# Projection chunks of the second mixer on crossing 64-row parts of the array, with turns and a score job between the crossings

**Trace summary.** How to read it: one execution, slowest core, us unless ns; L and a number is a source line. 1 busy time by engine, 2 the same in 40 slices (tenths; PEclk the granted TensorE clock), 3 DMA queues, 4 the chain that set the end, 5 groups by cost and what they waited for, 6 DMA issues and landing times.

```text
span 640.7 us, 11235 instructions
## 1 busy us (share of the span) xinstructions
PE 628.3 (98%) x4659; PEld 525.1 (82%) x4659; DVE 397.6 (62%) x512; ACT 310.9 (49%) x442; POOL 22.9 (4%) x68
## 2 busy tenths in 40 slices
PE   9999999999999999999999999999999999999995
PEld 6877766688888888888878888768889999999984
DVE  5895788867654444445688655777674544444446
ACT  6582589834544333343443454784364333344420
POOL 4000000001000000000000000000100000000002
PEclk9999999999999999999999999999999999999999
DMA  8993420036555555555534653323566555555501
GB/s 304 420 358 126 163 102 2 25 112 239 216 201 195 197 197 198 197 197 197 197 132 141 253 197 131 132 83 116 197 258 215 189 184 187 175 186 191 193 0 67
DMA packets 18878, 113.30 MB, mean 177 GB/s; under 512 B 2832, under 2 KB 3344, under 8 KB 6288
## 3 DMA queue, kind: packets, MB, share of 16 engines
q1 hardware_dynamic: 16672, 102.65, 44.3%
q10 hardware_dynamic: 1008, 5.77, 2.3%
q0 software_dynamic: 1152, 4.19, 1.9%
HBM read 111.56 MB, written 1.05 MB: 176 GB/s over the span
## 4 chain that ended last, share of the span: by engine, by line
PE 91%; DVE 5%; ACT 2%; issue 1%; DVEq 0%; ACTq 0%
PE ps L1498 27%; PE ps L1510 14%; PE ps L1147 12%; PE ps L1149 12%; PE ps L1148 12%; PE ps L1239 2%; PE ps L1371 2%; ACT arena L611 2%; DVE arena L959 1%; DVE neg_max L943 1%; PE ps L1229 1%; PE ps L1311 1%; PE ps L1182 1%; PE ps L1405 1%; PE ps L1190 1%
## 5 line engine op out<-in xcount | busy, mean ns | idle before, releaser
L768 DVE TENSOR_TENSOR w_lo<-raw,w_hi 128x2048 fp32r<-128x2048 f32 (+2 forms) x102 | 220.4, 2168 | 155.2 <-ACT w_hi L479 154.3
L479 ACT ACTIVATE w_hi<-raw 128x2048 fp32r<-128x2048 f32 (+2 forms) x102 | 185.1, 1818 | 166.6 <-PE ps L1498 115.6
L1147 PE MATMUL ps<-w_hi,a_hi 128*128 128x512 f32 x308 | 122.8, 399 | 0.6 <-DVE a_lo L768 0.6
L1149 PE MATMUL ps<-w_hi,a_lo 128*128 128x512 f32 x308 | 120.3, 390 | 0.0
L1148 PE MATMUL ps<-w_lo,a_hi 128*128 128x512 f32 x308 | 120.1, 390 | 0.0
L1498 PE MATMUL ps<-w_hi,a_hi 64*128 64x512 f32 x512 | 106.7, 393 | 0.0
L1498 PE MATMUL ps<-w_hi,a_lo 64*128 64x512 f32 x512 | 105.3, 387 | 0.0
L1498 PE MATMUL ps<-w_lo,a_hi 64*128 64x512 f32 x512 | 105.2, 387 | 0.0
L1147 PEld LDWEIGHTS ps<-w_hi,a_hi 128*128 128x128 f32 x308 | 57.8, 188 | 14.6 <-issue 1.7
L1149 PEld LDWEIGHTS ps<-w_hi,a_lo 128*128 128x128 f32 x308 | 57.8, 188 | 12.3
L1148 PEld LDWEIGHTS ps<-w_lo,a_hi 128*128 128x128 f32 x308 | 57.9, 188 | 11.2
(11 more groups left out here) (187 smaller groups left out, 663.2 us busy)
## 6 DMA issues: line engine op xcount, KB each, us to landing
raw<-stream SPq DMA_DIRECT2D x93, 1024.0 KB, 4.8
arena<-w ACTq DMA_DIRECT2D x4, 1024.0 KB, 13.0
rows<-norms POOLq DMA_DIRECT2D x8, 512.0 KB, 4.4
raw<-stream SPq DMA_DIRECT2D x4, 512.0 KB, 8.3
x_cols_raw<-x_cols SPq DMA_DIRECT2D x4, 256.0 KB, 6.6
x<-x_rows ACTq DMA_DIRECT2D x1, 1024.0 KB, 4.7
out<-x SPq DMA_DIRECT2D x3, 256.0 KB, 2.0
raw<-stream ACTq DMA_DIRECT2D x2, 256.0 KB, 4.9
```

The lines of the kernel that those rows point to most:

```text
L479: return nc.scalar.activation(dst, src, ACT.Copy, scale=scale)
L768: return nc.vector.tensor_tensor(dst, a, b, ALU.subtract)
L1147: nc.tensor.matmul(dst, hi, m_hi, start=start, stop=False)
L1149: return nc.tensor.matmul(dst, lo, m_hi, start=False, stop=stop)
```

**Timings so far.**

- time, median of 3 runs: 642.73 us (642.54 to 642.84)
- profiled execution, its own time: 642.41 us
- its span: 640.7 us
- TensorE matmuls busy: 628.3 us (98%)
- VectorE busy: 397.6 us (62%)
- ScalarE busy: 310.9 us (49%)
- granted TensorE clock, mean: 0.998 of full speed
- chain that ended last, by engine: PE 91%, DVE 5%, ACT 2%, issue 1%

**Computes.**

```python
def moba_mixer(h, pos, w_in, w_o):
    proj = h @ w_in                                  # 256x1024 by 1024x3072
    q = rope_partial(proj[..., :D_MODEL].reshape(B, S, H, hd), pos)
    k = rope_partial(proj[..., D_MODEL:2 * D_MODEL].reshape(B, S, H, hd), pos)
    v = proj[..., 2 * D_MODEL:].reshape(B, S, H, hd)
    ...
        s_own = jnp.einsum('bqhd,bhkd->bhqk', qc, k_own).astype(jnp.float32) * scale
        p = masked_softmax(...)
        o = ... + jnp.einsum('bhqk,bhkd->bqhd', p[..., k_eff * BLK:], v_own)
    return out @ w_o
```

**Modification.** Chunks 2 to 5 take the feed-forward's half-array form, made general in its bank. A chunk is a first crossing (both units, part p of the array on row half p) and a second crossing (both units, parts swapped), which waits for the first through a new semaphore. Between the crossings of chunks 2, 3 and 4 stand the turns of the rows of chunks 0, 1 and 2, now on 64-row parts (16 transposes of 64 rows in the place of 8 of 128); the turn of chunk 3 follows chunk 4, then score job 0. Score job 1 stands between the crossings of chunk 5. The copies out of the turned rows read the new PSUM order.

```diff
+        part_set_ps = ps[:, 4:6, :].rearrange("p q (n r) -> p n q r", r=HD)
...
+        def part_set_target(k, lo, hi):
+
+            return set_target(k, lo, hi).rearrange("p t (h q r) -> p (t h) q r", h=HALF, r=HD)
...
+            def copy_part_set(k):
+                act.wait_ge(turned, k + 1)
+                copy(part_set_target(k, 0, HD), part_set_ps[0:HD]).then_inc(set_a, 1)
...
                 if 2 <= n:
-                    copy_set(MQ0 + n - 2)
+                    copy_part_set(MQ0 + n - 2)
...
-            copy_set(MK1)
+            copy_part_set(MK1)
...
+            def turn_part_rows(k, b):
+
+                for t in range(4):
+                    for half in range(HALF):
+                        for part in range(2):
+                            on = slice(HD * part, HD * (part + 1))
+                            last = nc.tensor.transpose(part_set_ps[:, 2 * t + half, part, :],
+                                                       rows[on, b, half, P * t:P * (t + 1)], ident[on, on])
+                last.then_inc(turned, 1)
+
+            def crossed_rows(s, unit, first, bank):
+
+
+                for k in range(4):
+                    kt, at = 4 * unit + k, slice(512 * k, 512 * (k + 1))
+                    for n, (rows_of, weights_of) in enumerate(((a_hi, w_hi), (a_hi, w_lo), (a_lo, w_hi))):
+                        for part in range(2):
+                            on, half = slice(HD * part, HD * (part + 1)), first ^ part
+                            last = nc.tensor.matmul(ps[:, bank + half, :], rows_of[on, half, kt, :], weights_of[on, s, at],
+                                                    start=first == 0 and kt == 0 and n == 0,
+                                                    stop=first == 1 and kt == KT - 1 and n == 2)
+                return last
+
+            def first_crossing(u, bank):
+                pe.wait_ge(lo_ready, u + 1)
+                crossed_rows(u % SLOTS, 0, 0, bank)
+                pe.wait_ge(lo_ready, u + 2)
+                crossed_rows((u + 1) % SLOTS, 1, 0, bank).then_inc(chunk_crossed, 1)
+
+            def second_crossing(u, bank, crossings):
+
+                pe.wait_ge(chunk_crossed, crossings)
+                crossed_rows(u % SLOTS, 0, 1, bank).then_inc(w_used, 1)
+                crossed_rows((u + 1) % SLOTS, 1, 1, bank).then_inc(w_used, 1)
...
-            for n in range(MOBA_CHUNKS - 1):
-                if n == 0:
-                    first_chunk(U_MOBA, A_N0, 1, (0, 1), MOBA_BANKS[1])
-                elif n == 1:
-                    one_unit(U_MOBA + 2, 0, (2, 3), halves=(1,))
-                    one_unit(U_MOBA + 2, 1, (2, 3))
-                else:
-                    pe.wait_ge(evac, NSA_CHUNKS + n - 1)
-                    b = MOBA_BANKS[n]
-                    chunk(U_MOBA + 2 * n, (b, b + 1))
-                if 1 <= n:
-                    pe.wait_ge(roped, NSA_CHUNKS - 1 + n)
-                    set_free(MQ0 + n - 1)
-                    turn_rows(MQ0 + n - 1, (n - 1) % 2)
-
+            def turn_part_set(n):
+
+                pe.wait_ge(roped, NSA_CHUNKS + n)
+                set_free(MQ0 + n)
+                turn_part_rows(MQ0 + n, n % 2)
+
+            first_chunk(U_MOBA, A_N0, 1, (0, 1), MOBA_BANKS[1])
+            one_unit(U_MOBA + 2, 0, (2, 3), halves=(1,))
+            one_unit(U_MOBA + 2, 1, (2, 3))
+            for n in range(2, MOBA_CHUNKS - 1):
+                pe.wait_ge(evac, NSA_CHUNKS + n - 1)
+                first_crossing(U_MOBA + 2 * n, MOBA_BANKS[n])
+                turn_part_set(n - 2)
+                second_crossing(U_MOBA + 2 * n, MOBA_BANKS[n], n - 1)
+            turn_part_set(3)
             scores(moba_job, NSA_JOBS, 0)
+            pe.wait_ge(evac, NSA_CHUNKS + 5)
+            first_crossing(U_MOBA + 2 * 5, MOBA_BANKS[5])
             scores(moba_job, NSA_JOBS, 1)
-            pe.wait_ge(evac, NSA_CHUNKS + 5)
-            chunk(U_MOBA + 2 * 5, (6, 7))
+            second_crossing(U_MOBA + 2 * 5, MOBA_BANKS[5], 4)
             set_free(MK1 + 1)
             attend(**MOBA)
```

More of the change, by code:

```diff
@@ L230, in build @@
         crossed = sem("crossed")
+        chunk_crossed = sem("chunk_crossed")
         v_step = sem("v_step")
@@ L807, in copy_set, with copy_part_set @@
                 nc.vector.tensor_copy(set_target(k, HD, P), set_ps[HD:P]).then_inc(set_v, 1)
+            def copy_part_set(k):
+                dve.wait_ge(turned, k + 1)
+                nc.vector.tensor_copy(part_set_target(k, HD, P), part_set_ps[HD:P]).then_inc(set_v, 1)
             def copy_keys():
@@ L1488, in turn_last_hidden @@
                     return last
[L1490 to L1501, removed]
                 def crossed_down(s, half_of, c):
@@ L1520, in step @@
                     pe.wait_ge(lo_ready, at)
-                    crossed_rows(s0, 0, 0)
+                    crossed_rows(s0, 0, 0, 0)
                     pe.wait_ge(lo_ready, at + 1)
-                    crossed_rows(s1, 1, 0).then_inc(crossed, 1)
+                    crossed_rows(s1, 1, 0, 0).then_inc(crossed, 1)
                     pe.wait_ge(h_lo_ready, c0 + c)
@@ L1528, in step @@
                     pe.wait_ge(crossed, crossings + 1)
-                    crossed_rows(s0, 0, 1).then_inc(w_used, 1)
-                    crossed_rows(s1, 1, 1).then_inc(w_used, 1)
+                    crossed_rows(s0, 0, 1, 0).then_inc(w_used, 1)
+                    crossed_rows(s1, 1, 1, 0).then_inc(w_used, 1)
                     crossed_down(s_down, 0, 1).then_inc(crossed, 1)
```

**Estimate beforehand.** The TensorE array was taken to bound the stage, ScalarE and VectorE the attention from maxima 2; 2.2 us of delay less 1.1 us of turn gain made about 1.1 us slower: 643.8 us, between 642.7 and 644.7.

**After the run.** Run time stayed within half a per cent, up by 0.26%.

The changed kernel takes 644.22 us (median of 13 runs, 643.96 to 645.27), the kernel before 642.73 us (642.42 to 642.89): a ratio of 1.0026, with a 95% interval of 1.0019 to 1.0033, so 1.49 us slower.

The account below looks back on a forecast made before the run.

Parts of the forecast that it names:

- The delay: VectorE queue behind score job 1: remainders begin about 12.9 us after chunk 4, not 8.7, and maxima 2 about 2.2 us later.
- The gain of chunks 2 to 4: TensorE chunks 2, 3 and 4: less turn time gives about 0.37 us each, 1.1 us together.
- Sixteen part turns with the switch to matmuls: Between the crossings of chunks 2, 3 and 4: sixteen turns should take about 0.53 us, an estimate.
- about 0.3 us: Feed-forward, before the change: the cost read for eight 64-row turns and the switch to matmuls.
- the sum forecast: Whole kernel: 2.2 us of delay less 1.1 us of gain, about 1.1 us slower.
- Nothing gives that back: Attention from maxima 2 on: runs at the pace of ScalarE and VectorE, so the 2.2 us delay is not recovered.
- the wait at the crossing: Between the two crossings of chunks 2, 3 and 4: the wait fits under the turns.
- The forecast's rival: VectorE before maxima 2: remainders still fit into the idle time, kernel faster at 641.2 us; chance of faster 0.07.

**Why the prediction was right in its sum and what it left out.**

The main cause: the change moves score job 1 half a chunk later, and ScalarE and VectorE take their work in order, so that two weight roundings (3.7 us) and two remainders (4.5 us) are held up behind job 1's exponentials and hold up the maxima of job 2 in turn. With job 1 alone put back to where it was, the changed kernel took 641.25 us in the place of 644.22 us: its place costs 2.97 us. In the traces 2.35 us of that stand at the maxima of job 2 (51.55 against 49.20 us behind chunk 1); the rest comes behind them, with TensorE's slower clock. Moved alone in the kernel before, job 1 cost 2.84 us (645.57 against 642.73 us), so the place makes the loss without the half-array form too. All else in the change gains 1.48 us (642.73 less 641.25), which leaves the 1.49 us measured.

Point by point:

- The delay was forecast in that form: the two remainders beginning 12.9 us behind chunk 4 and the maxima of job 2 (maxima 2) coming 2.2 us late. In the trace the remainders begin 12.6 us behind chunk 4 and maxima 2 come 17.05 us behind it, where they came 15.20 us behind it before: 1.85 us late.
- The gain of chunks 2 to 4 was over-sized: 1.1 us forecast, 0.71 us in the trace (35.38 to 34.67 us). Sixteen part turns with the switch to matmuls were put at 0.53 us. They take 0.50 us for the turns and 0.09 us behind them (96 matmuls in 10.97 us instead of the 10.88 us taken from the feed-forward), 0.59 us in all, or 0.06 us more for each of three chunks. The forecast's own rows pointed there: its "about 0.3 us" for eight turns and the switch is 0.25 and 0.11, or 0.36 us, and with twice the turns 0.61 us. The other 0.2 us are the first crossing of chunk 2, behind whole-array matmuls: it takes 5.69 us where half of 10.97 us is 5.49 us. The Trainium skill, page "TensorEngine Tiling (Array Packing)", section "Tiling Modes", says that a change of the tiling mode drains TensorE; these 0.2 us agree, and no run isolates them.
- Both errors leave 1.85 less 0.71, or 1.1 us at maxima 2, which is the sum forecast (1.13 us in the trace). Two errors of 0.4 us cancelled, which was luck.
- "Nothing gives that back" held: no part of the delay is recovered before the output weights. But the forecast stopped at the delay and did not ask what TensorE does meanwhile. It idles 2.33 us and is then granted half its clock for 3.4 us, and in the attention its products do stand in the chain. With the wait filled by matmuls that nothing reads, the kernel took 643.72 us: this term is 0.50 us. Without it the time is about the 643.8 us that was held the likeliest; with it, it is 644.22 us. The price is that of this kernel: in two other kernels with such a wait, executions whose mean clock shows no fall were only 0.1 to 0.2 us faster than those with it.
- The claim held that the wait at the crossing, where the second waits for the first, fits under the turns. With nothing between the crossings the second one took 5.78 instead of 5.51 us, so the work put there is worth about 0.3 us; job 1 was the wrong work to put there.
- The forecast's rival, no delay and 641.2 us, is met by the kernel with job 1 put back (641.25 us). That too is partly luck: the three chunks give 0.7 us where the rival counted 1.1 us.

**What to carry to other kernels.**

Before an item is moved on the bounding engine to fill a small gap (0.3 us here), follow its results through the program order of the other engines: what stands behind it there moves with it, and the next thing that the bounding engine waits for may be at the end of that queue. The idle time just ahead of that next thing (2.05 us of VectorE here) is the whole allowance: here the queue moved by 4.0 us and overdrew it by about 1.9. A new wait on TensorE is priced as the wait and, by the granted clock behind it, the slower stretch that follows.

**What the runs showed of the hardware.**

- TensorE's clock fell behind a wait that looks short: after 2.33 us idle (and 0.54 us that had ended 1.4 us before) it was granted 2.4 GHz until 413.5 us, 1.6 us after the work had begun again, then 1.2 GHz for 3.4 us of unbroken work, then 2.4 GHz. After 1.85 us idle, in the profiled execution of the kernel with one of the two weight units taken ahead of job 1's maxima, it fell 0.3 us after the work had begun again, also for 3.4 us. With 18 bf16 matmuls in the wait of the changed kernel it did not fall.
- By the mean clock, the fall does not come in every execution (0.996 is the mean of the filled kernel's trace, which shows none). Of the kernel with the wait of 1.85 us, four of eleven executions had a mean clock of 0.993 or 0.994 (median 642.93 us) and seven one of 0.996 to 0.998 (642.70 us). With job 1 alone moved in the kernel before (a wait of 2.33 us), four of five had 0.993 or 0.994 (645.54 to 645.85 us), and one had 0.998 (645.45 us).
- The Trainium skill, page "TensorE: Matmul & The Clock Gate", section "Part 1: The HAM clock gate (the "warmup" mystery)", says that the clock has two states, half rate for an idle array and full rate for a busy one; the traces agree on the two levels, 0.50 and 1.00; the half level came here while TensorE was at work, behind an idle stretch.
- Two 64-row parts at work together are no faster than the whole array on these matmuls (10.97 against about 10.9 us a chunk), but on f32 turns they are: 16 turns of 64 rows take 0.50 us, 8 of 128 rows 0.88 us.
